# The first two attention units taken together, tile of x by tile of x, with five weight chunks ahead

**Trace summary.** The page is one execution under the profiler, slowest core; times in us unless marked ns, Lnnn a source line. Parts: engine busy times, 40 slices in busy tenths (PEclk is TensorE's granted clock), DMA queues, the critical chain, the costliest instruction groups (busy, mean ns, idle before and its releaser), DMA issues.

```text
span 1243.1 us, 24310 instructions; the slowest of 8 cores (1235.2 to 1243.1 us)
## 1 busy us (share of the span) xinstructions
PE 1086.7 (87%) x7712; PEld 557.9 (45%) x7712; DVE 829.2 (67%) x1078; ACT 568.0 (46%) x764; POOL 242.4 (20%) x265
## 2 busy tenths in 40 slices
PE   3669999988999899899899978688886999999980
PEld 1345465635464555464454643233332444444430
DVE  0245585696675795936886856988988336666676
ACT  2216555564635565537366446487686211111100
POOL 2233321223313222412132311110002000000011
PEclk8879999998999998999899989899998999999996
DMA  9994543423524334423253351261114501111121
GB/s 150 193 169 112 113 123 79 79 81 88 149 59 111 77 99 92 138 44 90 62 141 94 102 85 30 47 110 28 20 21 71 149 1 35 69 68 69 68 102 68
DMA packets 62282, 108.29 MB, mean 87 GB/s; under 512 B 8272, under 2 KB 36048, under 8 KB 62160
## 3 DMA queue, kind: packets, MB, share of 16 engines
q0 software_dynamic: 25168, 36.00, 19.6%
q1 hardware_dynamic: 36992, 70.74, 18.3%
HBM read 118.99 MB, written 8.39 MB: 102 GB/s over the span
## 4 chain that ended last, share of the span: by engine, by line
PE 54%; DVE 17%; issue 12%; DMA 9%; ACT 5%; SPq 1%; DVEq 1%; POOL 1%; POOLq 0%; ACTq 0%
PE pA L483 17%; DMA s_wbf<-s_arena 6%; PE pB L483 4%; PE pA L592 4%; DVE s_arena L876 3%; PE pT L483 3%; DMA s_XT<-xT 3%; DVE s_arena L846 3%; PE pSS L516 2%; PE pT L592 2%; PE pSS L686 2%; PE pY L686 2%; DVE s_arena L966 2%; PE pT L646 2%; PE pB L646 2%
## 5 line engine op out<-in xcount | busy, mean ns | idle before, releaser
L1115 POOL TENSOR_TENSOR s_arena<-s_arena 128x512 f32<-128x512 bf16 (+1 forms) x120 | 158.2, 1318 | 363.9 <-ACT s_arena L748 205.1
L483 PE MATMUL pA<-s_XT,s_wbf 128*128 128x512 bf16 x840 | 202.9, 388 | 20.8 <-DMA s_XT<-xT 17.8
L846 DVE TENSOR_TENSOR s_arena<-s_wbf,s_arena 128x512 f32<-128x512 bf16 (+1 forms) x120 | 91.1, 759 | 108.0 <-DMA s_wbf<-s_arena 105.0
L483 PEld LDWEIGHTS pA<-s_XT,s_wbf 128*128 128x128 bf16 x840 | 81.1, 101 | 127.4 <-issue 46.7
L722 ACT ACTIVATE s_arena<-pSS 128x1024 bf16<-128x1024 f32 x96 | 98.3, 1023 | 82.1 <-PE pSS L529 81.6
L859 DVE TENSOR_TENSOR s_arena<-s_arena 128x512 bf16<-128x512 f32 (+1 forms) x120 | 113.4, 945 | 20.2 <-DVE s_arena L846 17.3
L483 PE MATMUL pA<-s_XT 128*128 128x512 bf16 x512 | 118.2, 385 | 8.9 <-ACT s_arena L811 8.9
L483 PE MATMUL pT<-s_XT,s_wbf 128*128 128x512 bf16 (+1 forms) x416 | 100.6, 386 | 9.8 <-DVE s_arena L908 4.9
L483 PE MATMUL pB<-s_XT,s_wbf 128*128 128x512 bf16 x368 | 91.5, 393 | 8.6 <-DMA s_XT<-xT 4.8
L819 ACT ACTIVATE s_wbf<-pA,s_cst 128x512 f32<-128x512 f32 x32 | 22.0, 687 | 156.9 <-PE pA L483 156.9
L592 PE MATMUL pA<-s_wbf,s_XT 128*128 128x128 bf16 x1160 | 81.7, 234 | 13.4 <-DVE s_arena L908 10.2
(11 more groups left out here) (183 smaller groups left out, 1829.4 us busy)
## 6 DMA issues: line engine op xcount, KB each, us to landing
s_arena<-tab SPq DMA_DIRECT2D x68, 512.0 KB, 4.3
s_wbf<-win POOLq DMA_DIRECT2D x64, 256.0 KB, 4.9
s_wbf<-s_arena SPq DMA_DIRECT2D x232, 64.0 KB, 2.2
s_XT<-xT POOLq DMA_DIRECT2D x8, 1024.0 KB, 16.2
s_arena<-xres SPq DMA_DIRECT2D x16, 512.0 KB, 3.5
y<-s_arena SPq DMA_DIRECT2D x16, 512.0 KB, 2.7
s_XT<-win POOLq DMA_DIRECT2D x16, 256.0 KB, 5.8
s_arena<-wlp POOLq DMA_DIRECT2D x8, 256.0 KB, 6.9
```

The costliest lines, as they stand in the source:

```text
L483: ins = pe.matmul(dst, lhsT=w[:, 128 * kc:128 * kc + 128], rhs=mov(kc), start=(kc == 0), stop=(kc == 7))
L846: dve.tensor_tensor(out=t2[:, 0:cols], in0=ks[i % NKS][:, 0:cols], in1=TB[p % NTB][:, 512 + c0:512 + c0 + cols], op=ALU.mult).then_inc(s_t ...
L1115: pool.tensor_tensor(out=t1[rope % NT1][:, 0:cols], in0=kn[rope % NKN][:, 0:cols], in1=TB[p % NTB][:, c0:c0 + cols], op=ALU.mult).then_inc ...
```

**Timings so far.**

| what | value |
|---|---|
| time, median of 3 runs | 1244.92 us (1240.84 to 1291.06) |
| the profiled execution's own time | 1244.69 us |
| its span, slowest core (core 5) | 1243.1 us (others from 1235.2) |
| busy: TensorE, VectorE, ScalarE, GpSimd | 1086.7, 829.2, 568.0, 242.4 us |
| TensorE busy, 0 to 100 us | 59.4 us, granted clock 1.00, 0.77, 0.77, 0.78 in the four quarters |
| TensorE busy, 100 to 200 us | 99.6 us, granted clock 1.00 |
| DMA busy share, the four quarters of 0 to 100 us | 0.99, 1.13, 1.10, 0.71 |
| chain that ended last, 0 to 160 us | swap DMA 28.6%, x DMA 22.2%, TensorE most of the rest |

**Reference program.**

```python
proj = x @ w_in + b_in            # x: (4, 4096, 1024); q k v g_attn u_lru g_lru gate_logits
q, k = rope(q), rope(k)           # rotary, head dimension 64
for g, (window, dil) in enumerate(((128, 1), (512, 4), (2048, 16))):
    o_g, lse_g = dilated_band_attention(q[g], k[g], v[g], window, dil)
attn = sum(softmax(lse)[g] * o_g for g) * silu(g_attn);   y_a = attn @ w_attn_proj
u = causal_depthwise_conv(u_lru, conv_w, conv_b)          # width 4
h = rg_lru(u, ...)                # gated recurrence: h = a * h + sqrt(1 - a*a) * (i * u)
y_b = (h * silu(g_lru)) @ w_lru_proj
merged = sigmoid(gA) * y_a + sigmoid(gB) * y_b
x = layer_norm(2 ** 0.25 * x + merged @ w_out + b_out)
```

**Modification.** Units 0 and 1 are merged in the list: for each own tile of x the gate, k and q of unit 0 and k and q of unit 1 (five slots in place of three), then k of the halo of both, then v of unit 0. The v slots of unit 1 (five) come after that, and the nine steps of unit 0 run between these, where they ran between unit 1's 14 slots. Units 2 to 11 keep their slots. The halo's recurrence starts at slot 26.2 in place of 18.2, with a pitch of 5.75 slots in place of 6. Five weight chunks have buffers of their own at the start and are asked for ahead of the second tile of x (three before). The halo's tiles of x come in the order 3, 0, 1, 2 (3, 2, 1, 0 before). The small load of v's bias for unit 1 moves behind the rotations.

```diff
-    for u in range(12):
-        slots = unit_slots(u)
+    both = [slot for j in range(4) for u in range(2) for slot in unit_slots(u) if slot[0] != "v" and slot[3] == 4 + j]
+    both += [slot for u in range(2) for slot in unit_slots(u) if slot[0] != "v" and slot[3] < 4]
+    both += [slot for slot in unit_slots(0) if slot[0] == "v"]
+    units = [(None, both), (0, [slot for slot in unit_slots(1) if slot[0] == "v"])] + [(u - 1, unit_slots(u)) for u in range(2, 12)]
+    for inner, slots in units:
         n = len(slots)
         for i, slot in enumerate(slots):
             ev.append((float(at + i), slot))
-            if u:
-                ev += [(at + i + 0.1, ("step", u - 1, k)) for k in range(9) if k * n // 9 == i]
+            if inner is not None:
+                ev += [(at + i + 0.1, ("step", inner, k)) for k in range(9) if k * n // 9 == i]
         at += n
...
-    first, pitch = 18.2, (at - 16.0) / 32
+    first, pitch = 26.2, (at - 24.0) / 32
...
-    BUF[_key] = ((0, 4, 6)[_r] + _i % _size, _i // _size + 1)
-    LOADS.append((_first[_key], BUF[_key][0], _key, _done))
+    _b = (0, 4, 6)[_r] + _i % _size
+    if _r == 0:
+        _b = _i if _i < 5 else (_i - 5) % 4
+    _done = _held.get(_b, -1)
+    _uses[_b] = _uses.get(_b, 0) + 1
+    BUF[_key] = (_b, _uses[_b])
+    LOADS.append((_first[_key], _b, _key, _done))
+    _held[_b] = _last[_key]
...
-        ROPES = [sum(e[0] in "kq" and e[1] <= u for e in SLOTS) for u in range(12)]
+        ROPES = [1 + max(i for i, e in enumerate([e for e in SLOTS if e[0] in "kq"]) if e[1] <= u) for u in range(12)]
...
+                if i == ROPES[1]:
+                    sp.wait_ge(s_vk, VS[0])
+                    sp.dma_start(out=vb, in_=vb_d[1]).then_inc(d_vb, 16)
...
             load(0)
             load_x(4)
-            load(1)
-            load(2)
+            for i in range(1, 5):
+                load(i)
             load_x(5)
...
-            nextl = 3
+            nextl = 5
-            xnext = [6, 7, 3, 2, 1, 0]
+            xnext = [6, 7, 3, 0, 1, 2]
```

More of the change, by code:

```diff
@@ L120 @@
         _last[_key] = _n
-_rings = ([], [], [])
+_rings, _held, _uses = ([], [], []), {}, {}
 for _key in sorted(_first, key=lambda key: _first[key]):
@@ L124 @@
     _size, _i = (4, 1, 2)[_r], len(_rings[_r])
-    _done = _last[_rings[_r][_i - _size]] if _i >= _size else -1
-    BUF[_key] = ((0, 4, 6)[_r] + _i % _size, _i // _size + 1)
-    LOADS.append((_first[_key], BUF[_key][0], _key, _done))
+    _b = (0, 4, 6)[_r] + _i % _size
[6 more added lines that the diff above has]
+    _held[_b] = _last[_key]
     _rings[_r].append(_key)
@@ L139 @@
         PLAST[-1] = len(PIECE)
-UPIECE = [min(p for p, e in zip(PIECE, [e for e in SLOTS if e[0] in "kq"]) if e[1] == u) for u in range(12)]
+_kq = [e for e in SLOTS if e[0] in "kq"]
+VBAT = [3, -1] + [min(p for p, e in zip(PIECE, _kq) if e[1] == u) + 3 for u in range(2, 12)]
 def build():
@@ L428, in pieces @@
                     piece(p)
-                    if p - 3 in UPIECE:
-                        u = UPIECE.index(p - 3)
+                    if p in VBAT:
+                        u = VBAT.index(p)
                         if u:
@@ L1095, in pool_program @@
             n = rope = ev = 0
-            nextl = 3
-            xnext = [6, 7, 3, 2, 1, 0]
-            xprev = {6: 4, 7: 5, 3: 6, 2: 7, 1: 3, 0: 2}
+            nextl = 5
+            xnext = [6, 7, 3, 0, 1, 2]
+            xprev = {6: 4, 7: 5, 3: 6, 0: 7, 1: 3, 2: 0}
             for e in SLOTS:
```

**Estimate beforehand.** The front was taken as bound by the rotation path, not TensorE. Scores later than the work gained (0 to 5 us) and waits for the exponential (5 us) lose 5 to 10 us, taken as about 7: 1251 us, range 1233 to 1267 us.

**Effect.** The edit hardly moved the run time (+0.44%).

The changed kernel takes 1246.64 us (median of 9 runs) against 1240.94 us for the kernel before, run beside it: a ratio of 1.0044, with an interval of 1.0029 to 1.0058. That is some 5.5 us slower (3.6 to 7.2), and no change by the 2% bound. The forecast was 1251 us, in a range of 1233 to 1267 us. The two executions that were profiled lie closer together: 1246.64 us, and 1244.69 us for the kernel before, which is above that kernel's median.

What follows compares the result with a forecast made beforehand.

Steps and rivals of the forecast that it cites:

- The work brought forward: Ahead of unit 0's scores: eight full slots and a halo slot of unit 1, plus two slots, about 17 us.
- The rotations ahead of the scores: Before unit 0's scores: nine added rotations, 2.2 to 3 us each, make them start 17 to 22 us later.
- The mechanism given for it: In the first 82 us: swap DMAs beside the loads of x, 7 to 9 us each, slow the rotation path.
- The two chunks ahead of x: At the start: two extra chunks before the second tile of x, at most 5.8 us, counted as 4.
- The packed steps: Unit 0's nine steps among five v slots: about four wait for their exponential, 5 us lost.
- The recurrence's start: Shift of the halo's recurrence: moves work without adding any, no time counted.
- What the tables no longer loaded give back: Tables no longer loaded: a small gain, taking the 5 to 10 us lost to about 7 us.
- the front's two losses: Before and among unit 0's steps: later scores lose 0 to 5 us, waits for the exponential 5 us.
- The feared case: Swaps stay slow, 5 us for each of nine added rotations: scores 45 us later against 17 us gained, 1276 us.

**Why the prediction was right, and where its reasons were not.**

The main cause of the outcome is that a loss of some 10 us in the front is about half made good by the later start of the halo's recurrence, which the forecast put at nothing. Unit 0's scores start 21.6 us later (first exponential at 107.4 us against 85.8 us, medians of the cores) for about 17.4 us of TensorE work done ahead of them, a loss of 4.2 us. The nine steps of unit 0, packed two to a slot between five slots, lose 5.6 us. Against these 9.8 us, the recurrence's later start alone, in the kernel before, brings the last exponential of the attention 5.5 us forward (745.7 against 751.2 us) with as many matmuls done. 9.8 - 5.5 = 4.3 us; 5.5 us was measured, with an interval of 3.6 to 7.2 us. The sum is no more exact than that: in the two traces compared, the changed kernel's last exponential is 2.6 us later than before (753.8 us).

- **The work brought forward** was forecast as 17 us. It is eight slots of k or q of 1.73 us, a u slot of 1.73 us and a v slot of 1.79 us: 17.4 us. Right.
- **The rotations ahead of the scores** were forecast to end near 102 to 109 us and the scores to start 17 to 22 us later, at 2.2 to 3 us for each of nine added rotations, an estimate for which it named no row. Their last sines' product started at 102.8 us, at 2.64 us a rotation. The size was right.
- **The mechanism given for it, that the swap DMAs beside the loads of x bound the front, was wrong.** With the swaps of the first 18 rotations left out, the first exponential of the changed kernel moved only from 107.4 to 104.5 us, and that of the kernel before did not move forward at all (86.4 against 85.8 us). The swaps were long while DMA was busy (share above 1.1), but other waits stood right behind them: until 64 to 67 us GpSimd waits, ahead of each of the first six cosine products, for a tile of x to land, so each tile lets one rotation through; then VectorE and GpSimd together need 2.37 us a rotation even without swaps; and behind the rotations TensorE waits for a weight chunk that GpSimd asks for late, which in the changed kernel without swaps is its last wait ahead of the scores on all eight cores (0.9 to 3.6 us), and in the order before, without swaps, lands only at 81.4 us. The trace of the kernel before already had that wait: by the profile the slot ahead of the scores starts when the chunk lands on four of its cores, and on the other four when VectorE has copied a bank. The step that failed is the reading of the chain of waits: that a DMA stands in it as the last wait was taken to mean that the time behind it would fall if the DMA were faster. The wait for the chunk in the kernel before, core 0:

```profile
81.20 3.19 PE L483 MATMUL pT<-s_XT,s_wbf 128*128 128x512 bf16 x7 [6.43 <-DMA s_wbf<-win]
```

- **The two chunks ahead of x** were counted as 4 us on the second tile. They cost it 2.9 us (29.2 against 26.3 us, medians of the cores), but no time that shows: with the two asked for behind that tile the kernel took 1.0032 of the kernel before (1.0018 to 1.0046), as slow as the whole change (1.0044) within the noise, and unit 1's first k slot then waited 5.26 us for its chunk.
- **The packed steps** were forecast to lose 5 us in about four waits for an exponential. There are four, of 1.3 to 1.6 us, 5.6 us in all. With nine slots in place of five for the nine steps, and the 18 rotations still ahead, the waits are gone, the stretch from the first exponential to unit 2's is 5.5 to 6.8 us shorter on the cores compared, and the kernel took 0.9967 of the kernel before (0.9927 to 1.0008). This is shown to be a cause.
- **The recurrence's start** was said to move work without adding any. That is the term that was missed: alone, in the kernel before, it makes the kernel 0.57% faster (interval 0.27 to 0.88%), some 7 us. That is shown by a run; where the time comes from is read from the traces. TensorE's waits for VectorE and ScalarE between 250 and 460 us fall from 15.1 to 10.3 us, but a wait right behind grows from about 2 to 4.5 us, and over the whole kernel its idle time is the same (154.4 and 154.6 us). Its busy time falls by 3.9 us for the same matmuls, as the granted clock between 250 and 460 us goes from 0.96 to 0.98 up to 0.99 to 1.00. The idle time includes a first exponential that came 2.1 us later than before (87.9 against 85.8 us), for a reason that is not known. So most of the gain is in the clock, which in the kernel before fell behind waits of some 3 us, and not in the sum of the waits. What in the meeting of u slots and v slots makes the waits there shorter was not tried and stays open.
- **What the tables no longer loaded give back**, which was in the sum as a small gain, was not isolated. Nor were the order of the halo's tiles and the moved load of v's bias run alone.

That the number came so near is in part luck. The forecast was 6 us above the 1244.92 us then measured for the kernel before, and 5.5 us was the outcome. But the front's two losses, forecast as 0 to 5 and 5 us, came to 9.8 us and not to the 7 us that were taken, and the gain of some 5 us that brought the time back came from the part that was put at nothing. The feared case, rotations that stay at 5 us each once x is in, did not come: they took 2.64 us.

No run shows that merging the two units pays. With only k of unit 1 taken early and nine slots for nine steps, the kernel took 0.9956 of the kernel before (0.9940 to 0.9972), not below the 0.9943 (0.9912 to 0.9973) that the recurrence's later start gives alone.

**What to carry to other kernels.**

Work brought into a start-up stall is free only if it needs nothing of what causes the stall: here every added slot of 1.73 us on TensorE also added a rotation of 2.64 us to the serial path in front of the first scores. When work is taken out of a stretch, look at what it was covering there: the k and q slots hid the exponential of each step. And a DMA that ends a wait in the chain is not yet the limit; look at what each other engine on the path waits for in the same microseconds before pricing its removal. Last, a fall of waits in one stretch is not yet a gain: add up the engine's idle and busy time over the whole kernel. Here 5 us less waiting in the stretch looked at came to nothing in the sum, and the gain stood in the busy time of the same matmuls, by the granted clock.

**What the runs showed of the hardware.**

VectorE and GpSimd stretch each other. In the changed kernel without swaps, VectorE's addition of two SBUF operands (128x512) takes 0.69 us with GpSimd idle and 1.47 us while GpSimd multiplies, and GpSimd's product of 1.17 us is recorded with 1.67 us. A rotation of a product on each engine and an addition thus takes 2.37 us, near the 0.69 + 0.69 + 1.17 = 2.55 us that they would need one after the other. The Trainium skill says in "SBUF — State Buffer", section "SBUF: two separate sides", that VectorE (with two SBUF inputs) and GpSimd (reading SBUF) take a shared pair of ports as an exclusive lock, the loser being blocked for the whole instruction; the 1.47 and 2.37 us of these rows agree.

A DMA of 64 KB between partitions of SBUF took 8.7 and 8.8 us in the changed kernel's chain of waits beside the bulk loads of x (DMA busy share 1.12 and 1.16 in the quarters from 25 to 75 us), and 1.9 to 3.2 us behind them.

TensorE's granted clock moved with its waits. In the kernel before (core 3) it fell to 0.50, the 1.2 GHz level, at 280.0 and 293.7 us, right after waits of 3.2 and 2.9 us; with the recurrence's start moved alone, the two waits there were 1.9 and 2.7 us and it stayed at 1.00. The same 7712 matmuls kept TensorE busy for 1083.3 us before and 1079.4 us then (means of the six cores with every matmul on record).
